# State contributions before score products, and later sums of squares, in an encoder layer that overlaps three groups

**Trace summary.** How to read it: one execution, slowest core, us unless ns; L and a number is a source line. 1 busy time by engine, 2 the same in 40 slices (tenths; PEclk the granted TensorE clock), 3 DMA queues, 4 the chain that set the end, 5 groups by cost and what they waited for, 6 DMA issues and landing times.

```text
span 1485.3 us, 23013 instructions; the slowest of 8 cores (1470.2 to 1485.3 us)
## 1 busy us (share of the span) xinstructions
PE 1278.8 (86%) x7662; PEld 640.3 (43%) x7662; DVE 906.1 (61%) x1129; ACT 876.4 (59%) x1495; POOL 702.7 (47%) x534
## 2 busy tenths in 40 slices
PE   0688777999999699999999699999999699999661
PEld 0444233454545245454544244454545244544420
DVE  0444375575757757666667666666667575757454
ACT  0456463767667276767676366766675466756642
POOL 0234241646464445555564455555554445555443
PEclk9999898999999899999999799999999899999676
DMA  6874735313131441212131613121223613030072
GB/s 217 288 246 147 230 114 180 114 58 114 58 114 65 112 158 71 100 62 109 58 121 70 207 52 120 52 106 66 98 81 114 212 57 115 1 124 5 29 241 76
DMA packets 55048, 169.37 MB, mean 114 GB/s; under 512 B 6956, under 2 KB 11948, under 8 KB 53912
## 3 DMA queue, kind: packets, MB, share of 16 engines
q1 hardware_dynamic: 51956, 167.37, 32.4%
q10 hardware_dynamic: 2980, 0.53, 0.2%
HBM read 132.49 MB, written 35.40 MB: 113 GB/s over the span
## 4 chain that ended last, share of the span: by engine, by line
PE 47%; DVE 15%; issue 13%; ACT 8%; DMA 7%; POOL 7%; ACTq 2%; SPq 1%; DVEq 0%; POOLq 0%
PE bank L253 42%; PE bank L297 4%; POOL Sp L1370 4%; DVE WOG L1068 2%; DVE E L1138 2%; ACT XN L660 2%; DVE STMP L1105 2%; DVE SPb L1124 2%; DMA XN<-xp 1%; DVE MIXB L1156 1%; DVE SG L1113 1%; DMA X<-w_in 1%; DVE KT L1155 1%; ACTq L594 1%; ACT SBF L775 1%
## 5 line engine op out<-in xcount | busy, mean ns | idle before, releaser
L253 PE MATMUL bank<-HT,Win 128*128 128x512 bf16 (+1 forms) x2720 | 615.7, 375 | 34.4 <-ACT Q L689 16.2
L253 PEld LDWEIGHTS bank<-HT,Win 128*128 128x128 bf16 x2720 | 245.2, 100 | 309.5 <-issue 55.9
L253 PE MATMUL bank<-Win,HT 128*128 128x512 bf16 (+1 forms) x1040 | 241.7, 387 | 8.0 <-POOL Win L1404 3.1
L1370 POOL TENSOR_TENSOR Sp<-STMP,DEC 128x512 f32<-128x512 f32 x128 | 140.7, 1099 | 212.7 <-DVE STMP L1105 109.7
L1362 POOL TENSOR_TENSOR X<-X,SHF 128x1024 f32<-128x1024 f32 x64 | 196.7, 3098 | 40.6 <-DVE X L1078 40.6
L1105 DVE TENSOR_TENSOR STMP<-bank,Sp 128x512 f32<-128x512 f32 x128 | 88.3, 690 | 177.5 <-POOL Sp L1370 125.7
L253 PEld LDWEIGHTS bank<-Win,HT 128*128 128x128 bf16 (+1 forms) x1040 | 101.9, 100 | 125.3 <-issue 17.0
L1380 POOL TENSOR_TENSOR MIXA<-SG,SPb 128x512 bf16<-128x512 f32 (+1 forms) x68 | 90.0, 1324 | 131.3 <-DVE SPb L1124 129.9
L1389 POOL TENSOR_TENSOR KI<-TH,EI 128x512 bf16<-128x512 f32 (+1 forms) x68 | 89.8, 1321 | 125.2 <-ACT EI L746 124.3
L253 PE MATMUL bank<-WOG,MIXA 128*128 128x512 bf16 x512 | 129.5, 393 | 22.4 <-DVE WOG L1068 16.5
L1078 DVE SCALAR_TENSOR_TENSOR X<-X,RST,GF 128x1024 f32<-128x1024 f32 x64 | 124.7, 2002 | 21.4 <-POOL RST L1354 15.7
(11 more groups left out here) (147 smaller groups left out, 1779.9 us busy)
## 6 DMA issues: line engine op xcount, KB each, us to landing
XN<-xp SPq DMA_DIRECT2D x64, 512.0 KB, 5.8
X<-xp SPq DMA_DIRECT2D x64, 512.0 KB, 5.8
yp<-X SPq DMA_DIRECT2D x64, 512.0 KB, 3.0
XN<-w_out SPq DMA_DIRECT2D x24, 512.0 KB, 5.2
X<-w_ada SPq DMA_DIRECT2D x8, 1024.0 KB, 6.7
X<-w_adaf SPq DMA_DIRECT2D x8, 1024.0 KB, 6.4
X<-w_in SPq DMA_DIRECT2D x6, 1024.0 KB, 15.0
WOG<-w_in SPq DMA_DIRECT2D x5, 1024.0 KB, 15.2
```

The source lines that it names most:

```text
L253: return nc.tensor.matmul(out, lhsT, rhs, start=start, stop=True, skip_group_check=True)
L1370: nc.gpsimd.tensor_tensor(state(p, n), STMP[:], DEC[:, n, :].unsqueeze(2).broadcast_to([128, 4, 128]), ALU.mult)._wait_ge(s_stmp.sem, s_st ...
```

**Starting point.**

- time, median of 3 runs: 1485.27 us (1482.5 to 1485.54)
- the profiled execution's own time: 1486.9 us
- its span on the slowest core (core 1): 1485.3 us
- TensorE matmul busy: 1278.8 us (86%)
- VectorE busy: 906.1 us (61%)
- ScalarE busy: 876.4 us (59%)
- GpSimd busy: 702.7 us (47%)
- chain that ended last: PE 47%, DVE 15%, issue 13%, ACT 8%, DMA 7%, POOL 7%
- mean granted TensorE clock, core 1: 0.946 of full

**Computes.**

```python
def mixer_layer(x, c, S0, ...):
    shift, scale, gate = jnp.split(silu(c) @ w_ada + b_ada, 3, axis=-1)
    h = rmsnorm(x, norm_g) * (1.0 + scale[:, None]) + shift[:, None]
    z = h @ w_in                       # u | v | ga | q | f | i | gb, 512 columns each
    v = layernorm(v, ln_v_g, ln_v_b)
    sp = einsum('gij,bnjgc->bnigc', Wm, vr) + b_sp     # chunks of 128 positions
    a_out = u * sp * silu(ga)
    qf, kf, log_f = silu(qb), 1 - fg, log(fg)          # fg = lb + (1-lb)*sigmoid(fb)
    b = cumsum(log_f); q_dec = q * exp(b); k_inv = k * exp(-b)
    att = where(causal, einsum(q_dec, k_inv), 0)       # per block
    S -> exp(b_last) * S + k_end^T v                   # state, block after block
    o = att @ v + q_dec @ S_start
    b_out = rmsnorm(o, gnorm_g) * silu(gb)
    out = concatenate([a_out, b_out]) @ w_out
    return x + gate[:, None] * out, S_fin, v
# then: final rmsnorm with its own scale and shift
```

**Modification.** The same operations in another order. On TensorE the eight state contributions go into the q chunks (from the second on), the gb chunks and the first ga chunk; the four score products go from the q chunks to the ga chunks. The other engines follow: state copies and state updates start a stage earlier, the masks on the scores come behind the last state drain, the sums of squares of the next group go from the q stage to the gb stage, and its reciprocal root (`pool_rstd`) behind all eight state updates.

```diff
--- before.py
+++ after.py
@@ -467,15 +467,18 @@
             pe_kt(pe, p, h)
         for h in range(4):
             pe_fm(pe, g, "q", h, OQ, s_q, (s_qs, s_qs.at(g, h)))
+            if h:
+                pe_ds(pe, p, h - 1)
+            pe_modf(pe, it, h)
+        for h in range(4):
+            pe_fm(pe, g, "gb", h, OGB, s_gb, (s_sgb, s_sgb.at(g, h)))
+            pe_ds(pe, p, 3 + h)
+            pe_modf(pe, it, 4 + h)
+        for h in range(4):
+            pe_fm(pe, g, "ga", h, OGA, s_ga, (s_sg, s_sg.at(g, h)))
+            if h == 0:
+                pe_ds(pe, p, 7)
             pe_att(pe, p, h)
-            pe_modf(pe, it, h)
-        for h in range(4):
-            pe_fm(pe, g, "gb", h, OGB, s_gb, (s_sgb, s_sgb.at(g, h)))
-            pe_ds(pe, p, h)
-            pe_modf(pe, it, 4 + h)
-        for h in range(4):
-            pe_fm(pe, g, "ga", h, OGA, s_ga, (s_sg, s_sg.at(g, h)))
-            pe_ds(pe, p, 4 + h)
             pe_modf(pe, it, 8 + h)
         for cg in (0, 1):
             pe_fm(pe, g, "u", cg, OU, s_u, (s_ug, s_ug.at(g, cg)))
@@ -815,24 +818,24 @@
         act_cast_f(act, it, 1)
         for h in range(4):
             act_q(act, g, h)
-            act_sq(act, g + 1, h)
+            act_sbf(act, p, h)
             if h == 1:
                 act_cast_f(act, it, 3)
         act_cast_f(act, it, 5)
         for h in range(4):
             act_gb(act, g, h)
-            act_sbf(act, p, h)
+            act_sbf(act, p, 4 + h)
+            act_sq(act, g + 1, h)
             if h == 1:
                 act_cast_f(act, it, 7)
         act_cast_f(act, it, 9)
         for h in range(4):
             act_ga(act, g, h)
-            act_sbf(act, p, 4 + h)
             if h == 1:
-                act_xn(act, g + 1, 1)
                 act_cast_f(act, it, 11)
             if h == 2:
-                act_xn(act, g + 1, 3)
+                act_xn(act, g + 1, 1)
+        act_xn(act, g + 1, 3)
         act_ln(act, g, 0)
         act_ln(act, g, 1)
         act_osq(act, p, 0)
@@ -1204,29 +1207,29 @@
         dve_wout(dve, sq, 6)
         dve_wout(dve, sq, 7)
         dve_cast_f(dve, it, 0)
-        dve_att(dve, p, 0)
-        dve_att(dve, p, 1)
+        dve_stmp(dve, p, 0)
+        dve_stmp(dve, p, 1)
         dve_cast_f(dve, it, 2)
-        dve_att(dve, p, 2)
-        dve_att(dve, p, 3)
+        dve_stmp(dve, p, 2)
         dve_cast_f(dve, it, 4)
         dve_cast_w(dve, it, 3)
         dve_modr(dve, it, 0)
-        dve_stmp(dve, p, 0)
-        dve_stmp(dve, p, 1)
+        dve_stmp(dve, p, 3)
+        dve_stmp(dve, p, 4)
         dve_cast_f(dve, it, 6)
-        dve_xn(dve, g + 1, 0)
-        dve_stmp(dve, p, 2)
-        dve_xn(dve, g + 1, 2)
-        dve_stmp(dve, p, 3)
+        dve_stmp(dve, p, 5)
+        dve_stmp(dve, p, 6)
         dve_cast_f(dve, it, 8)
         dve_cast_w(dve, it, 4)
         dve_modr(dve, it, 1)
-        dve_stmp(dve, p, 4)
-        dve_stmp(dve, p, 5)
+        dve_stmp(dve, p, 7)
+        dve_att(dve, p, 0)
+        dve_xn(dve, g + 1, 0)
+        dve_att(dve, p, 1)
         dve_cast_f(dve, it, 10)
-        dve_stmp(dve, p, 6)
-        dve_stmp(dve, p, 7)
+        dve_xn(dve, g + 1, 2)
+        dve_att(dve, p, 2)
+        dve_att(dve, p, 3)
         dve_modr(dve, it, 2)
         dve_vf(dve, g)
         dve_cast_w(dve, it, 5)
@@ -1413,11 +1416,9 @@
         for t in range(4):
             pool_y(pool, q, t)
         pool_cast_w(pool, it, 3)
-        pool_s(pool, p, 0)
-        pool_s(pool, p, 1)
+        for n in range(8):
+            pool_s(pool, p, n)
         pool_rstd(pool, g + 1)
-        for n in range(2, 8):
-            pool_s(pool, p, n)
         pool_cast_w(pool, it, 4)
         pool_cast_w(pool, it, 5)
         pool_mixa(pool, g, 0)
```

More of the change, by code:

```diff
@@ L469, in pe_iter @@
             pe_fm(pe, g, "q", h, OQ, s_q, (s_qs, s_qs.at(g, h)))
-            pe_att(pe, p, h)
+            if h:
+                pe_ds(pe, p, h - 1)
             pe_modf(pe, it, h)
@@ L477, in pe_iter @@
             pe_fm(pe, g, "ga", h, OGA, s_ga, (s_sg, s_sg.at(g, h)))
-            pe_ds(pe, p, 4 + h)
+            if h == 0:
+                pe_ds(pe, p, 7)
+            pe_att(pe, p, h)
             pe_modf(pe, it, 8 + h)
```

**Forecast.** The prediction took TensorE as the limit in ordinary iterations, hardly waiting. It summed 1485.27 + 19 (eleven ordinary iterations) - 18 (three building WOG) to near 1487 us, range 1468 to 1506, with chance 0.51 of slower.

**Outcome.** The edit cost 0.81% of the run time.

| | before | after |
|---|---|---|
| time, median | 1485.4 us | 1498.41 us |
| ratio, with its 95% interval | | 1.0081 (1.0052 to 1.0111) |
| the profiled execution's own time | 1486.9 us | 1494.71 us |
| span of the slowest core | 1485.3 us | 1493.2 us |

The changed kernel is slower by 0.8%. One of its four executions took 1601.15 us, with the four cores of one die at a granted clock of about 0.85; it is in the median above but not in the ratio, and the median of the other three is 1496.97 us. The page of the kernel after, slowest core (core 0; before it was core 1): span, busy times, engines of the chain.

A forecast was written before the change was run, and what follows sets the result against it.

The forecast's parts named there:

- its two terms: Whole kernel: eleven ordinary iterations with later scan and u drains, +19 us; three iterations building WOG, -18 us.
- In an ordinary iteration the slip is 1.7 us: VectorE, ordinary iterations: scan and u drains start 1.7 us later and TensorE waits that much longer; eleven iterations, +19 us.
- ScalarE idles until the first state update and then has the sums behind the state copies: ScalarE, ordinary iterations: sums of squares, about 1.1 us each, follow the state copies; RSTD at 692.2 instead of 681.8.
- VectorE has four masks and two scalings left then: VectorE at Ln (696.3 instead of 694.68): four masked scores and two scalings remain, so scan and u drains start 1.7 us later.
- An iteration that builds WOG resumes 6 us earlier: TensorE, three iterations: goes one chunk further, waits for the first state update, resumes about 6 us earlier; -18 us in all.
- most favourable case: Whole kernel: VectorE's later start absorbed to a 0.6 us slip, WOG iterations save 8 us each; 1485 + 7 - 24 = 1468 us.
- Iterations 0 and 1 wait for weights: First two iterations: they wait for weights; no change in time was entered for them in the sum.

**Why the prediction was right, and which of its terms was off.**

The forecast was 1487 us, slower a little more likely than not, with 1468 to 1506 as the range; 1498.41 us was measured, ratio 1.0081. The mechanisms of the steady state were right. That the forecast came so near is in part luck: its two terms were both too small, the loss by 4 us and the saving by 6, so that these errors partly cancel. A third term, which it put at nothing, measured 9.4 us and decided how much slower the kernel became.

In what follows an iteration is ordinary if it does not build WOG (2, 3, 4, 6, 7, 8, 10, 11, 12, 14). Its mark is the start of the small VectorE operation `dve_nb`. RSTD is the reciprocal root of the sums of squares (`pool_rstd`); the XN scalings are the operations that multiply XN by it. Ln on ScalarE and the scan on VectorE behind it begin the running sum of the recurrence, and a u drain is VectorE's read of a finished u chunk out of PSUM, behind the scan in VectorE's queue. WOG is the set of output weights that three iterations (5, 9, 13) build anew; q, gb, ga and u name the parts of the input projection in the order in which TensorE computes them; a mask is VectorE's product on a score.

**The main cause of the outcome.** The change moves the sums of squares of the next group behind the gb drains, and RSTD behind all state updates. What stands behind RSTD in the in-order queues then comes late: in ten ordinary iterations the XN scalings, and behind them Ln and the first scan (10 x 2.24 = 22.4 us), and in iteration 0 a cast of weights on GpSimd (7.5 us in that iteration). Against these 29.9 us stand 3 x 8.1 = 24.3 us saved in the iterations that build WOG, and 1.9 us more are lost in iteration 1. Both losses were tested by an edit of their own. With only the four XN scalings of ordinary iterations moved behind the first scan the kernel took 1476.13 us (0.9908 of before) at 76.2 us an iteration instead of 78.3, so that loss is repaired whole. With only that cast put ahead of RSTD iteration 0 took 66.4 us instead of 71.3, where it took 63.7 before: 4.8 of the 7.5 us are shown to be the cast, and the other 2.7 stay open (the kernel took 1492.11 us, 1.0006).

**"In an ordinary iteration the slip is 1.7 us": right, and by the steps it named; it measured 2.24.** From the mark of an iteration the forecast had RSTD ready at 31.2 us, the last scaling on ScalarE done at 34.1 and Ln starting at 35.3; measured 31.1, 33.8 and 35.1. Before, Ln started at 33.7. The first scan starts 1.4 us later than before and takes 2.06 instead of 1.50 us, which makes 2.0; the forecast had no term for the longer scan. The rest, 0.2 us in the mean, is a lower TensorE clock behind the wait in 11 of the 80 iterations (mean granted clock 0.98 in these, 1.00 in the others). Eleven iterations were counted; ten grew. In iteration 15 the next group is the sample group with one sum of squares and one scaling, and it took 71.85 us instead of 71.75.

**"ScalarE idles until the first state update and then has the sums behind the state copies": half of it.** True of the queue, but not alone the cause of the late RSTD. With the sums taken in that idle time RSTD came only 0.4 us sooner, since it also stands behind the eighth state update on GpSimd; most ordinary iterations took 77.7 to 78.0 us, but 24 of 80, where the changed kernel had 11, ran partly at the lower clock, and the mean was 78.25 instead of 78.31. With RSTD moved between the second and third update as well it stayed at 78.0: RSTD and a scaling on VectorE then stood inside the chain of state updates, which ended 2.0 us later, and Ln came at 35.9 us, later yet. What helped was to move the scalings, which wait for RSTD, and to leave RSTD late.

**"VectorE has four masks and two scalings left then": right, as a second limit close behind.** With ScalarE's scalings alone moved, the first scan started only 0.5 us sooner; with VectorE's moved too, 2.3 us. The move on ScalarE alone still brought most of the gain (76.8 us an iteration), because the scan then began ahead of a GpSimd product and took 1.22 instead of 2.06 us.

**"An iteration that builds WOG resumes 6 us earlier": right in its steps, 8.1 in size.** In iteration 9 on core 1 TensorE's two long waits fell from 8.78 and 5.44 us to 6.01 and 1.74, which is 6.5 us, and its other waits from 2.9 to 1.4. That iteration became 10.5 us shorter on this core (97.1 to 86.6); the last 2.5 us are matmul time, 79.95 us before and 77.46 after, at a mean granted clock of 0.89 and 0.94, for which the forecast had no term. The forecast's reason was that scores come later and that q drains no longer stand behind sums waiting for XN. The second half is shown: with the sums back in the q stage of these iterations alone they took 96.16 us and the kernel 1526.48. The first half was not tested apart. The forecast's most favourable case, 8 us saved in each of these iterations with a slip of only 0.6 us, had this saving right and the slip wrong.

**"Iterations 0 and 1 wait for weights": the step that failed.** The forecast gave them no term. Iteration 0 takes 7.5 us more. On core 0 GpSimd waits 14.07 us for the sums, with a weight cast behind them whose data were there at 86 us when the cast was put ahead, and two chunks of TensorE waited for casts, 5.24 and 4.37 us, where before one did, 3.07. Waiting for weights is no slack when the cast itself stands in a queue behind something that the change delays. Iteration 1 takes 1.9 us more; that was not tried apart, and its cause is open.

**The sum.** The forecast's terms, +19 - 18 on 1485.27, make 1486.3 and not 1487; that changes nothing. With the measured terms +22.4 - 24.3 + 7.5 + 1.9 + 0.2 = +7.7 us, close to the difference of the profiled executions (7.8). The profiled execution of the changed kernel was its fastest (1494.71 us); between 1485.4 and 1496.97 us lie 11.6 us, and no trace shows where the other 4 went.

**What to carry to other kernels.**

When a small result such as a reciprocal root is moved later, list every instruction that stands behind it and behind its users in each in-order queue, not only the users: here it was Ln, a scan and a weight cast that paid. If the users themselves have slack (the transposes that need XN come 20 us later), move them behind what is urgent rather than moving the producer back: that took an ordinary iteration from 78.3 to 76.2 us, while moving the producer back left it at 78.0. Do the same sum for the first iterations apart, because operations that exist only there stand in the same queues.

**What the runs showed of the hardware that was not expected.**

**When a scan on VectorE and a product on GpSimd meet, the one that starts first keeps its time and the other is stretched until both fit one after the other.** In the changed kernel GpSimd's product (the timeline of ordinary iteration 7, core 1) stands first:

```profile
699.41 1.27 POOL L1383 TENSOR_TENSOR MIXA<-SG,SPb 128x512 bf16<-128x512 f32 x1 [4.58 <-DVE SPb L1127]
```

The scan began 0.29 us behind it and took 2.06 us. With the scalings moved on ScalarE alone the scan began 0.16 us ahead of the product and took 1.22, and the product 2.12. The loser's end is the winner's end plus about its own undisturbed time: 699.41 + 1.27 + 1.22 = 701.90 against 701.76. This holds throughout the eight profiled executions: 1336 scans of this size that met no GpSimd instruction took 1.21 to 1.23 us, and all 1436 that began during such a product and met no other GpSimd instruction ended 0.10 to 0.15 us before that sum. The Trainium skill (SBUF — State Buffer, "Who interferes with whom") says that a VectorE instruction with two SBUF inputs contends with a GpSimd instruction that reads SBUF, and in "SBUF: two separate sides" that whichever starts first has the port pair for the whole instruction; these numbers agree, for a scan. So a scan that started 0.5 us sooner, now ahead of the product, became 0.84 us shorter, on the chain that sets the iteration.

**A lower TensorE clock can follow a wait of under 2 us and cost as much again.** 11 of the 80 ordinary iterations of the changed kernel took 79.7 us or more instead of 78.0. Before the change, where the wait for the last u drain was 0.9 to 1.2 us, there were none of these. In iteration 4 on core 1 TensorE waited 1.71 us for the last u drain and then ran sixteen matmuls in 5.13 us where 3.61 is usual. The windows behind that wait on core 1 (granted clock is the column behind POOL):

```profile
464.00:468.00 4.00, 3.48 (x9) 1.32 (x10) 2.30 (x4) 2.45 (x5) 3.27 (x3) 0.62 0.03 6
468.00:480.00 12.00, 12.00 (x72) 7.35 (x70) 9.12 (x12) 6.98 (x11) 7.02 (x6) 0.99 0.00 1
```

The granted clock is 0.62 of full in the mean of the first window and back at 0.99 in the next, so part of it ran at 1.2 instead of 2.4 GHz. In all eight profiled executions the 60 ordinary iterations of over 79 us have a mean granted clock of 0.98, and each of the other 580 has 1.00. Most iterations with a wait of 1.6 us show no such fall. The length of that wait does not decide it alone: with the sums of squares of ordinary iterations back in the q stage it was the same 1.55 to 2.2 us and 24 of 80 iterations were long, and with the XN scalings moved on ScalarE alone it was 1.44 to 2.1 us and none of 80 was. What tells them apart was not found.
